# Gathers 1 to 5 join the plan of shared expert rows, with six row slots instead of five

### What is the reference?

```python
g = softmax(top-16 scores)                      # per token and head
u_sel, v_sel = expert_u[expert], expert_v[expert]
act = gelu(einsum('btd,bthkd->bthk', xt, u_sel))
out = einsum('bthk,bthkd->btd', g * act, v_sel)
h = h + out
h = h + sigmoid(rms_norm(h) @ ple_gate) * (p @ ple_proj)
```

### Which lines change?

The plan covers gathers 1 to 31, so gathers 1 to 5 can own a row too; since they are issued before the plan is ready, none of their own rows is left out. The area `yt`, where the plan keeps its one-hots, is the sixth slot, so gather 5 is issued only when the plan has looked up all its columns; scratch moves elsewhere. The partner gates of gathers 1 to 5 are fetched behind gather 6. VectorE takes both dots of gathers 1 to 4 in one stretch and only then weights all four; TensorE makes the partner inputs of gathers 1 to 5 ahead of the value matmuls of gather 1. Two late tiles are issued when gather 29 has landed and 28 slots' values were used; the others wait as before for the value matmuls of gather 29 (the last two for those of gather 30).

```diff
-SLOTS = 5
+SLOTS = 6
 LATE_FROM = 30
+LATE_FIRST = 2
 WARM = 5
+OWNER_FROM = 1
+JOINTLY = 5
 PLAIN = 6
 OWNER_END = 26
-JOINED = PICKS - PLAIN
-FIRST_HALF = PK - PLAIN
-OWNERS = OWNER_END - PLAIN
+JOINED = PICKS - OWNER_FROM
+FIRST_HALF = PK - OWNER_FROM
+CODED = 5
+OWNERS = OWNER_END - OWNER_FROM
 GROUP = 4
 GROUPS = (JOINED + GROUP - 1) // GROUP
-SPARED_FROM = 3
-KEPT_FROM = PICKS - SLOTS
...
-    return PLAIN <= n < OWNER_END
+    return OWNER_FROM <= n < OWNER_END
+
+
+def gated_with_row(n):
+
+    return owner(n) and n >= PLAIN
 
 
 def landings(n):
 
-    return sum(1 + owner(m) for m in range(n % SLOTS, n + 1, SLOTS))
+    return sum(1 + gated_with_row(m) for m in range(n % SLOTS, n + 1, SLOTS))
...
+    PICKED = [cut(later, 2 * j * D, 2 * D) for j in range(3)] + [cut(stage, 2 * j * D, 2 * D) for j in range(2)] + [cut(ytreg, 0, 2 * D)]
...
-    areas += [cut(ytreg, j * D, D) for j in range(2)]
-    freed = [PICKED[pick_slot(LATE_FROM - 3 + j // 2)][:, j % 2 * D:(j % 2 + 1) * D] for j in range(len(LATE) - 3)]
+    freed = [PICKED[pick_slot(PICKS - SLOTS + j // 2)][:, j % 2 * D:(j % 2 + 1) * D] for j in range(len(LATE) - 1)]
...
     SEEN = cut_half(ytreg, 0, JOINED, 2, PN)
-    _off = JOINED * PN
-    PAIRH = cut_half(ytreg, _off, 2, PN)
-    IDENTH = cut_half(ytreg, _off + PN, P)
-    WHOT = cut(ytreg, _off + PN + P // 2, 2, P)
-    WHOHOT = cut_half(ytreg, D, OWNERS, Q)
-    JUNK = cut(ytreg, 0, D)
+    IDENTH = cut_half(COS, 4 * PN, P)
+    WHOT, WHOHOT = cut(work, 3072, 2, P), cut_half(work, 3072 + 2 * P, OWNERS, Q)
+    JUNK = cut(ring[:, RING_POS["query", KC - 1] % RING, :], 0, D)
     FIRSTH = cut_half(ring[:, RING_POS["query", KC - 1] % RING, :], 0, JOINED, PN)
     FIRSTT = cut_half(work, 3072, JOINED, P)
     FIRSTT_FLAT = cut_half(work, 3072, JOINED * P)
-    TWICE, SUMMED = cut(SIN, 0, PN), cut(SIN, PN, PN)
+    TWICE, SUMMED, PAIRH = cut(SIN, 0, PN), cut(SIN, PN, PN), cut_half(SIN, 2 * PN, 2, PN)
...
-    TURNBANK = (6, 7, 0, 1, 2, 3, 6)
-    LOOKBANK = (0, 1, 2, 3, 6, 7, 0)
+    TURNBANK = (6, 7, 0, 1, 2, 3, 6, 7)
+    LOOKBANK = (0, 1, 2, 3, 6, 7, 0, 1)
...
                 if (kind, k) == LATE[0]:
                     sp.wait_ge(gates_ready, 1)
                     sp.dma_start(gate_table.rearrange("(p n) one -> p (n one)", n=PICKS), GATEF).then_inc(table_stored, 16)
+                    sp.wait_ge(v_used, LATE_FROM - 2)
+                    sp.wait_ge(picked[pick_slot(LATE_FROM - 1)], 16 * landings(LATE_FROM - 1))
+                if (kind, k) == LATE[LATE_FIRST]:
                     sp.wait_ge(v_used, LATE_FROM)
                 if (kind, k) == LATE[-2]:
                     sp.wait_ge(v_used, LATE_FROM + 1)
...
-                j = n - PLAIN
+                j = n - OWNER_FROM
+                landed = picked[pick_slot(n)] if gated_with_row(n) else first_gates
                 nc.gpsimd.indirect_dma_start(MATEG[:, j:j + 1], None, gate_table,
                                              bass.IndirectOffsetOnAxis(ap=GIDX[:, j:j + 1], axis=0),
-                                             bounds_check=last_gate, oob_is_err=False).then_inc(picked[pick_slot(n)], 16)
+                                             bounds_check=last_gate, oob_is_err=False).then_inc(landed, 16)
...
-                nc.gpsimd.memset(LOW[:, 1:2], 0.0).then_inc(plan_ready, 1)
+                nc.gpsimd.memset(LOW[:, 0:PLAIN - OWNER_FROM], 0.0).then_inc(plan_ready, 1)
                 nc.gpsimd.memset(LOW[:, OWNERS:JOINED], float(P * OWNER_END)).then_inc(plan_ready, 1)
-                nc.gpsimd.memset(HIGH[:, 0:1], float(P * (PLAIN + 2))).then_inc(plan_ready, 1)
+                nc.gpsimd.memset(HIGH[:, 0:PLAIN - OWNER_FROM], float(P * PLAIN)).then_inc(plan_ready, 1)
                 nc.gpsimd.memset(HIGH[:, OWNERS:JOINED], 1.0e6).then_inc(plan_ready, 1)
...
             for n in range(PICKS - 1):
+                if n == SLOTS - 1:
+                    pool.wait_ge(seen_ready, 4)
+                    js = slice(CODED, FIRST_HALF)
+                    nc.gpsimd.tensor_tensor(SEEN[:, js, 1, :], SEEN[:, js, 0, :], CODEC[:, js].unsqueeze(2).broadcast_to([P, FIRST_HALF - CODED, PN]),
+                                            ALU.mult).then_inc(plan_set, 1)
+                    pool.wait_ge(found_ready, JOINED)
                 if n == PLAIN:
                     pool.wait_ge(skip_ready, 1)
                 if n >= SLOTS:
@@ -545,7 +558,9 @@
                 if n == PLAIN:
                     pool.wait_ge(gidx_ready, 1)
                     pool.wait_ge(table_stored, 16)
-                if owner(n):
+                    for m in range(OWNER_FROM, PLAIN):
+                        gather_gates(m)
+                if gated_with_row(n):
                     gather_gates(n)
...
                 for j in range(FIRST_HALF):
-                    ins = nc.scalar.activation(dst[:, j, :], IOTA, ACT.Square, scale=-1.0, bias=E12[:, which, PLAIN + j:PLAIN + j + 1])
+                    ins = nc.scalar.activation(dst[:, j, :], IOTA, ACT.Square, scale=-1.0, bias=E12[:, which, OWNER_FROM + j:OWNER_FROM + j + 1])
...
+                    act.wait_ge(folded, 1)
+                if g == OWNER_FROM:
+                    act.wait_ge(folded, 2)
...
-            for j in range(FIRST_HALF):
+            for j in range(CODED):
                 coded(j)
             gate_exp(1)
...
             for g in range(PICKS):
-                if owner(g + 1):
+                if owner(g + 1) and g >= OWNER_FROM:
                     who_turned(g + 1)
                 gelu(g)
+                if g == OWNER_FROM - 1:
+                    who_turned(OWNER_FROM)
...
-                nc.vector.scalar_tensor_tensor(out=JUNK if SPARED_FROM <= g < KEPT_FROM else row, in0=row, scalar=1.0, in1=HN2R,
+                nc.vector.scalar_tensor_tensor(out=JUNK if g >= OWNER_FROM else row, in0=row, scalar=1.0, in1=HN2R,
...
                 seq(nc.vector.scalar_tensor_tensor(out=EXPF[:, joined], in0=SKIP, scalar=float(2 * ROWS), in1=EXPF[:, joined],
                                                    op0=ALU.mult, op1=ALU.add))
-                nc.vector.tensor_copy(IDX[:, joined], EXPF[:, joined]).then_inc(skip_ready, 1)
+                nc.vector.tensor_copy(IDX[:, PLAIN:PICKS], EXPF[:, PLAIN:PICKS]).then_inc(skip_ready, 1)
...
             def mates_weighted(g):
 
-                j = g - PLAIN
+                j = g - OWNER_FROM
                 if j:
                     dve.wait_ge(dg2_ready, j)
+                else:
+                    dve.wait_ge(first_gates, 16 * (PLAIN - OWNER_FROM))
                 seq(nc.vector.tensor_scalar(WHOG, TOKENS[:, 0:Q], WHO[:, j:j + 1], MATEG[:, j:j + 1], ALU.is_equal, ALU.mult))
                 dve.wait_ge(dg_ready, g + 1)
                 dve.wait_ge(gelu2_ready, j + 1)
...
-            fold_gates(slice(0, PLAIN), GATEF[:, 0:PLAIN], gated)
+            fold_gates(slice(0, OWNER_FROM), GATEF[:, 0:OWNER_FROM])
             dve.wait_ge(rep_ready, B4)
             dot(0)
             find_pairs()
-            dot(1)
             look_up()
             choose_rows()
-            dot(2)
             choose_mates()
-            for g in range(3, PICKS):
-                if g == KEPT_FROM:
-                    dve.wait_ge(u2_used, OWNERS)
+            name_mates()
+            for g in range(OWNER_FROM, PICKS):
+                if OWNER_FROM < g < JOINTLY:
+                    dve.wait_ge(u2_used, g - OWNER_FROM)
                 dot(g)
                 if owner(g):
                     mates_dot(g)
+                if g == JOINTLY - 1:
+                    for m in range(OWNER_FROM, JOINTLY):
+                        mates_weighted(m)
+                elif owner(g) and g >= JOINTLY:
                     mates_weighted(g)
...
-                pe.wait_ge(code_ready, j + 1)
+                if CODED <= j < FIRST_HALF:
+                    pe.wait_ge(plan_set, 7)
+                else:
+                    pe.wait_ge(code_ready, j + 1 if j < CODED else CODED + j - FIRST_HALF + 1)
...
-                if j == GROUP * (GROUPS - 1):
-                    pe.wait_ge(turned_ready, TURNBANK.index(TURNBANK[group]) + 1)
+                before = TURNBANK.index(TURNBANK[group])
+                if o == 0 and before < group:
+                    pe.wait_ge(turned_ready, before + 1)
...
             for g in range(PICKS):
                 if g == 0:
                     look_pairs_up()
-                if owner(g + 1):
+                if g == OWNER_FROM:
+                    for m in range(OWNER_FROM, JOINTLY + 1):
+                        mates_inputs(m)
+                elif owner(g + 1) and g >= JOINTLY:
                     mates_inputs(g + 1)
...
                 if owner(g):
-                    pe.wait_ge(dg2_ready, g - PLAIN + 1)
...
```

(42 more changed lines are left out.)

### What does the profiler show before the change?

How to read it: one execution, slowest core, us unless ns; L and a number is a source line. 1 busy time by engine, 2 the same in 40 slices (tenths; PEclk the granted TensorE clock), 3 DMA queues, 4 the chain that set the end, 5 groups by cost and what they waited for, 6 DMA issues and landing times.

```text
span 544.4 us, 8583 instructions; the slowest of 8 cores (538.2 to 544.4 us)
## 1 busy us (share of the span) xinstructions
PE 381.3 (70%) x2984; PEld 217.9 (40%) x2984; DVE 257.8 (47%) x467; ACT 130.6 (24%) x346; POOL 167.6 (31%) x148
## 2 busy tenths in 40 slices
PE   3889999899999989967456126255657566753694
PEld 3658776776898957712011015011111111100330
DVE  2620431650472861101000679848888888974401
ACT  3432424442332412100010087011111111110100
POOL 1764675932264720000000030562342333122000
PEclk9899999998999999975675556655565655655696
DMA  8999999999999999999999999999999999999695
GB/s 225 327 343 330 340 341 335 328 333 344 341 325 331 333 337 343 340 333 339 328 346 339 344 343 319 333 348 329 343 343 343 341 338 334 332 343 332 226 320 214
DMA packets 22395, 178.39 MB, mean 328 GB/s; under 512 B 3607, under 2 KB 4151, under 8 KB 4711
## 3 DMA queue, kind: packets, MB, share of 16 engines
q1 hardware_dynamic: 16962, 114.97, 62.8%
q0 software_dynamic: 5392, 62.88, 34.0%
HBM read 181.81 MB, written 0.28 MB: 334 GB/s over the span
## 4 chain that ended last, share of the span: by engine, by line
DMA 42%; PE 31%; issue 8%; DVE 8%; SPq 7%; POOL 2%; ACT 2%; DVEq 0%; ACTq 0%; POOLq 0%
DMA subkeys<-gate_table,own_t 14%; DMA ring<-in_w_query 6%; DMA ring<-in_w_out 6%; DMA ring<-in_w_k 5%; DMA later<-in_w_proj 5%; PE banks0to L1277 5%; PE banks0to L1273 5%; PE banks0to L1274 4%; SPq L450 3%; DMA stage<-in_uv,expert_index 3%; SPq L466 3%; PE banks0to L1330 3%; PE banks0to L1206 2%; DMA stage<-in_xtok 2%; PE bank L1569 2%
## 5 line engine op out<-in xcount | busy, mean ns | idle before, releaser
L526 POOL TENSOR_TENSOR w_lo<-ring,w_hi 128x512 fp32r<-128x512 f32 x64 | 86.6, 1380 | 52.8 <-ACT w_hi L570 52.1
L1206 PE MATMUL banks0to<-ring,own_t 128*32 128x512 f32 x384 | 57.2, 714 | 21.4 <-DMA ring<-in_w_query 13.7
L1544 PE MATMUL banks0to<-hn,yt 32*128 32x512 f32 x160 | 37.5, 1018 | 46.7 <-DVE yt L1144 46.2
L1273 PE MATMUL banks0to<-x_hi,w_hi 128*128 128x256 f32 x256 | 66.2, 290 | 4.0 <-DVE x_lo L410 2.7
L480 POOL DMA_INDIRECT later<-in_uv,expert_index x19 | 22.4, 1180 | 142.1 <-PE bank L1569 73.3
L1274 PE MATMUL banks0to<-x_lo,w_hi 128*128 128x256 f32 x256 | 64.7, 285 | 0.0
L570 ACT ACTIVATE w_hi<-ring 128x512 fp32r<-128x512 f32 (+1 forms) x68 | 38.9, 611 | 76.8 <-DMA ring<-in_w_k 48.7
L1273 PEld LDWEIGHTS banks0to<-x_hi,w_hi 128*128 128x128 f32 x256 | 49.4, 193 | 7.4 <-issue 7.4
L1274 PEld LDWEIGHTS banks0to<-x_lo,w_hi 128*128 128x128 f32 x256 | 49.5, 193 | 0.0
L1569 PE MATMUL bank<-later,work 128*32 128x512 f32 x160 | 35.7, 985 | 16.7 <-ACT work L741 14.6
L1277 PE MATMUL banks0to<-x_hi,w_lo 128*128 128x256 f32 x256 | 42.3, 289 | 2.2 <-POOL w_lo L526 2.0
(11 more groups left out here) (291 smaller groups left out, 544.1 us busy)
## 6 DMA issues: line engine op xcount, KB each, us to landing
ring<-in_w_k SPq DMA_DIRECT2D x16, 1024.0 KB, 16.9
ring<-in_w_q SPq DMA_DIRECT2D x16, 1024.0 KB, 17.9
ring<-in_w_query SPq DMA_DIRECT2D x13, 1024.0 KB, 32.8
ring<-in_w_v SPq DMA_DIRECT2D x12, 1024.0 KB, 19.4
ring<-in_w_out SPq DMA_DIRECT2D x11, 1024.0 KB, 22.9
ring<-in_w_idx SPq DMA_DIRECT2D x8, 1040.0 KB, 26.4
ring<-in_w_gate SPq DMA_DIRECT2D x8, 1024.0 KB, 32.6
stage<-in_w_gate SPq DMA_DIRECT2D x4, 1024.0 KB, 22.0
```

What stands on the lines that cost most here:

```text
L526: nc.gpsimd.tensor_tensor(low, w, high.bitcast(F32), ALU.subtract).then_inc(lo_ready, 1)
L1206: ins = mm(blocks(bank, b), lhsT, w[:, BW * b:BW * (b + 1)], start=first, stop=last)
L1273: mm(dst, WH[:, u, c], XH[:, k, :], start=k == 0, stop=False)
L1544: ins = mm(ps[b], WHOT[own, j % 2, :], HN[own, :], start=True, stop=True)
```

### What were the times without the change?

| | |
|---|---|
| median of 3 runs | 543.25 us |
| profiled execution | 546.04 us, span 544.4 us on core 4 |
| spans of the cores | 538.2 to 544.4 us |
| PE, DVE, ACT, POOL busy | 381.3, 257.8, 130.6, 167.6 us |
| moved by DMA | 178.39 MB, mean 328 GB/s |
| chain that ended last | DMA 42%, PE 31%, issue 8%, DVE 8%, SPq 7% |

### What was predicted before the run?

The prediction took the DMA engines to bound the kernel where the change acts. Its sum was 543.25 + 10.5 (idle engines) - 4.7 (skipped rows) - 4 (early late tiles) = 545.0 us, range 540.5 to 549.

### Did it help?

New time over old: 1.0286, so slower.

The changed kernel took 559.17 us (median of 4 runs, 558.33 to 570.18) against 543.31 us of the kernel before; the ratio is 1.0286 (95% interval 1.0264 to 1.0308). That is slower, as forecast, but by 15.9 us where 1.8 were forecast, and outside the range of 540.5 to 549.

The account below looks back on a forecast made before the run.

Parts of the forecast that it names:

- idle stretch: Behind the plan, gather 7 waits for gather 1's value matmuls after the joint dots: some 10.5 us with idle DMA engines.
- left-out rows: In the gathers, owners among gathers 1 to 5 skip about 100 more rows: 1.6 MB, 4.7 us gained.
- early late tiles: Before the late tiles, two tiles issued at gather 29's landing fill most of 4.7 us of DMA idling: 4 us gained.
- the other side: Shorter joint stretch or longer gathers 5 and 6: only 6 us idle, both gains whole, 540 us; chance faster (over 0.3%) 0.24.

### Why the prediction had the direction and missed the size

**The main cause.** The changed kernel is slower because its DMA engines, which bound the stage, stand idle for 16.8 us soon after the plan is ready, in the window from 30 to 75 us after the first gather's issue (mean of the eight cores; 0.3 us in the kernel before). Gathers 1 to 4 got a second dot each, all eight dots stand in one stretch of VectorE, and the slot that gather 7 needs is freed only by gather 1's value matmuls behind them, while only gathers 5 and 6 are queued. With owners starting at gather 3 instead of 1, and all else as changed, the idle stretch was 0.7 us and the ratio to the kernel before 1.0001 (0.995 to 1.0052). With the same owners, but gathers 1 and 2 weighted and used ahead of 3 and 4, it was 9.6 us, and the kernel was 6.7 us above the kernel before on its chip where the changed kernel was 13.8 above on another (both over the cores with a granted clock of at least 0.77).

**The forecast of the idle stretch was right in mechanism and small in size.** It said 10.5 us, from 366 to 376.5; the profiled core showed 15.7, from about 364.3 to 380. Three parts make the difference. Gathers 5 and 6 had landed 1.7 us earlier than the forecast took over from the kernel before. The dots of gathers 1 to 4 began at 353.22, where the forecast had the plan end near 350 us as before. And gather 7's data came 2.4 us after its issue started at 377.65, where 1.5 were counted. From the end of the dots to the issue it took 5.0 us, against 5.5 counted.

The plan ended later although two row dots had left it. The same point came at 350.47 in the kernel before. The first gather was issued 1.8 us later (316.15 against 314.39; the change doesn't explain this), one VectorE operation took 3.35 us instead of 1.22, and the look-up of 31 columns took 1.1 us more than that of 26. The two dots, 4.5 us, gave only part of this back, as VectorE now waited 1.04 and 0.86 us for TensorE where it had done them.

**The left-out rows were right.** The forecast was 1.6 MB and 4.7 us less for the gathers; measured were 1.59 MB in the mean of the cores, 4.7 us at 335 GB/s (1.72 MB on the slowest core). The count of pairs of gathers (310 before, 130 more) was enough for this.

**The early late tiles were the step that failed outright.** The prediction credited 4 us for filling the hole in the transfers before the late tiles. The hole was filled, and the time came back at the end. On the kernel before, with only the two tiles issued early, the ratio was 1.0042 (0.9965 to 1.0119): idle time around the late tiles fell from 2.9 to 0.4 us, and that in the tail (from 15 us after the first late tile's issue to the end) rose from 6.2 to 9.8. What happened between is that gather 31 came later. Its second half landed 18.1 us after its issue in the kernel before and 27.3 us in the changed one (means of the eight cores); with only the early tiles added to the kernel before it was 24.9 us (four cores), and with all late tiles issued as before in the changed kernel 20.1. The tiles and the gathers share engines that were full already: on core 4 of the changed kernel, from 515 to 532.5 us, while gather 31 was awaited, the queue of the gathers moved 1.39 MB and that of the tiles 4.33 MB; the 1.39 MB alone are 4.1 us at 335 GB/s. The Trainium skill says the same of the engines (DMA: Bandwidth & Descriptors, section "Issuing engines are not separate DMA queues"): transfers started from different engines run on the same 16 DMA engines and interleave. This case's trace agrees, with these two numbers. Behind gather 31 the last stage multiplied all 16 gate tiles without one wait for a transfer on any of the eight cores (in 16.0 us on core 4): it was bound by the start of its matmuls, and no longer by its last tile.

**The sum, with what was measured.** Idle soon after the plan +16.5 us (16.8 less 0.3; +10.5 forecast), rows left out -4.7 (-4.7 forecast), late tiles and tail together +1.3 (0.9 + 9.5 against 2.9 + 6.2; -4 forecast): +13.1 us, where 1.8 were forecast. The mean span from the first gather's issue to the end grew by 12.5 us (from 228.2 to 240.7), so the terms close to 0.6 us. So 6.0 us of the miss are the size of the idle stretch and 5.3 the credit for the tiles. The rest of the measured 15.9 us, 2.8, was not taken apart: about 1 us of it lies ahead of the first gather, in work that the change doesn't touch, and what is left may be the spread between executions.

**The forecast for the other side did not come.** A faster kernel, of 540 us, needed only 6 us of idle engines and both gains whole; even the order with gathers 1 and 2 used first kept 9.6 us, as VectorE waited 4.6 us for the last partner gates, which landed near 370 us.

### What carries over to other kernels?

Where the DMA queue is the bound, draw for each transfer what frees its buffer, and count the work ahead of that release against the transfers still queued: a saving of 5 us in bytes is lost if a batch of 19 us of dots stands ahead of a release with two gathers of about 6 us queued. Extra work on the first buffers was dearer here than on later ones; leaving the first two gathers plain removed the whole stretch (0.7 us left).

A hole in the transfers ahead of the last stage is worth filling only if what fills it doesn't delay the last input of that stage. Before crediting it, check which ends last in the stage, its transfers or its matmuls, and by how much.

### What did the runs show that was not expected?

Small indirect fetches weren't fast. In the order with gathers 1 and 2 used first, VectorE waited 4.6 us for the five partner gates of gathers 1 to 5, though each fetch brings only 128 values. GpSimd issued the five one after the other behind gather 6, from 354.18 to 363.97 us, the last at 361.93, and the wait ended at 370.07, 8.1 us after that issue. How much of this is the row of issues and how much the rows queued ahead of them was not tested.

A VectorE operation on 128 x 1024 elements took 3.35 us instead of 1.22 where it met a product of 2.55 us on GpSimd, which the change moved there. On core 4 (start, duration, engine):

```profile
328.67 2.55 POOL L550 TENSOR_TENSOR yt<-yt,plan_const 128x1280 f16<-128x1280 f16 x1 [6.03 <-ACT yt L734]
...
327.81 1.22 DVE L1076 TENSOR_TENSOR yt<-bias,plan_const 128x1024 f16<-128x1024 f32 x1 [0.62 <-DVE bias L1067]
328.95 3.35 DVE L1076 TENSOR_TENSOR ring<-bias,plan_const 128x1024 f16<-128x1024 f32 x1
332.22 1.21 DVE L1076 TENSOR_TENSOR yt<-bias,plan_const 128x1024 f16<-128x1024 f32 x1
```

With owners from gather 6 the product had ended 2.6 us before the first of the four such operations (four cores read), and each took 1.21 to 1.23 us. So work moved to GpSimd delayed VectorE by 2.1 us, on the way to the plan's end.

The slot arrangement was nearly free: the sixth slot, filled only when the plan had ended, left the engines full (0.5 us idle behind the plan with owners from gather 6), and the kernel was no faster for it (ratio 1.0022, 0.9974 to 1.007).
